# Job order, run-ahead of chunk splits, top-k places and split engines of a hybrid decoder layer laid out anew

**Profile.** One profiled execution on the slowest core, in us unless ns is written; L12 is line 12 of the kernel. 1 busy time (PEld: TensorE's weight loads), 2 busy tenths in 40 slices (PEclk: granted clock), 3 DMA queues, 4 the chain that ended last, 5 costly groups with the idle time before them and its releaser, 6 DMA issues.

```text
span 455.0 us, 6064 instructions; the slowest of 8 cores (446.8 to 455.0 us)
## 1 busy us (share of the span) xinstructions
PE 421.4 (93%) x2376; PEld 357.5 (79%) x2378; DVE 331.2 (73%) x401; ACT 219.6 (48%) x288; POOL 158.6 (35%) x119
## 2 busy tenths in 40 slices
PE   7684996999999999999999999999998999997796
PEld 3463885887888889999999999898786778866554
DVE  3865569634567689799997999979437848697841
ACT  2684663262647976231246412331638346596300
POOL 2280620139410213343233439375400542326220
PEclk9996996999999999999999999999999999999899
DMA  7966683060124151020345054532172063594101
GB/s 209 302 212 204 191 292 119 0 232 0 48 91 140 48 179 53 1 94 1 123 161 179 1 202 168 182 101 90 46 252 73 1 198 126 181 319 148 46 1 46
DMA packets 16782, 57.59 MB, mean 127 GB/s; under 512 B 1905, under 2 KB 1905, under 8 KB 16753
## 3 DMA queue, kind: packets, MB, share of 16 engines
q1 hardware_dynamic: 16754, 57.21, 37.7%
HBM read 56.67 MB, written 0.52 MB: 126 GB/s over the span
## 4 chain that ended last, share of the span: by engine, by line
PE 77%; DVE 13%; ACT 4%; DMA 3%; issue 2%; SPq 0%; ACTq 0%; DVEq 0%
PE pj L1259 21%; PE pj L1260 20%; PE pj L1261 20%; PE px L1404 3%; DVE w_lo L951 3%; PE px L1626 2%; DMA raw<-in_w 2%; PE pj L1412 2%; PE px L1451 2%; PE px L1581 1%; DVE w_hi L945 1%; DVE score L1000 1%; DVE m L999 1%; DVE k_low L1224 1%; PE px L1477 1%
## 5 line engine op out<-in xcount | busy, mean ns | idle before, releaser
L598 POOL TENSOR_TENSOR w_lo<-raw,w_hi 128x1024 fp32r<-128x1024 f32 x43 | 110.2, 2583 | 184.4 <-DVE w_hi L945 140.0
L1259 PE MATMUL pj<-w_hi,h_hi 128*128 128x256 f32 (+1 forms) x358 | 116.3, 325 | 5.9 <-DVE h_lo L935 4.4
L1261 PE MATMUL pj<-w_hi,h_lo 128*128 128x256 f32 (+1 forms) x358 | 113.7, 318 | 0.0
L1260 PE MATMUL pj<-w_lo,h_hi 128*128 128x256 f32 (+1 forms) x358 | 113.7, 317 | 0.0
L1259 PEld LDWEIGHTS pj<-w_hi,h_hi 128*128 128x128 f32 x358 | 69.0, 193 | 11.5 <-issue 5.1
L951 DVE TENSOR_TENSOR w_lo<-raw,w_hi 128x1024 fp32r<-128x1024 f32 x48 | 66.8, 1412 | 11.1 <-ACT w_hi L706 10.2
L1261 PEld LDWEIGHTS pj<-w_hi,h_lo 128*128 128x128 f32 x358 | 69.1, 193 | 4.5
L1260 PEld LDWEIGHTS pj<-w_lo,h_hi 128*128 128x128 f32 x358 | 69.2, 193 | 4.1 <-issue 0.2
L706 ACT ACTIVATE w_hi<-raw 128x1024 fp32r<-128x1024 f32 x51 | 52.0, 1054 | 32.1 <-DMA raw<-in_w 30.4
L1259 PE MATMUL pj<-h_hi,w_hi 128*128 128x512 f32 x144 | 58.0, 403 | 0.3 <-issue 0.3
L1260 PE MATMUL pj<-h_lo,w_hi 128*128 128x512 f32 x144 | 56.8, 394 | 0.0
(11 more groups left out here) (256 smaller groups left out, 694.2 us busy)
## 6 DMA issues: line engine op xcount, KB each, us to landing
raw<-in_w SPq DMA_DIRECT2D x91, 512.0 KB, 4.5
xt<-in_x SPq DMA_DIRECT2D x8, 512.0 KB, 5.2
h_raw<-in_w SPq DMA_DIRECT2D x6, 512.0 KB, 6.4
xt<-in_mem SPq DMA_DIRECT2D x2, 512.0 KB, 10.3
xo<-in_x SPq DMA_DIRECT2D x1, 512.0 KB, 3.2
out<-xo SPq DMA_DIRECT2D x2, 256.0 KB, 2.1
params<-in_params SPq DMA_DIRECT2D x1, 42.5 KB, 12.4
gains<-in_gains SPq DMA_DIRECT2D x1, 8.0 KB
```

Source lines behind the costliest of these rows:

```text
L598: pool.tensor_tensor(lo_of(c), raw_of(c), hi_of(c).bitcast(F32), ALU.subtract).then_inc(sem("w_lo_pool"), 1)
L1259: pe.matmul(o, a_hi, b_hi, start=first, stop=False)
L1260: pe.matmul(o, a_hi, b_lo, start=False, stop=False)
L1261: return pe.matmul(o, a_lo, b_hi, start=False, stop=last)
```

**Timings so far.**

| | before |
|---|---|
| median of 3 runs | 456.49 us (456.44 to 457.43) |
| the profiled execution's own time | 456.72 us |
| span of its slowest core | 455.0 us (8 cores: 446.8 to 455.0) |
| TensorE busy (matmuls) | 421.4 us, 93% |
| VectorE busy | 331.2 us, 73% |
| ScalarE busy | 219.6 us, 48% |
| GpSimd busy | 158.6 us, 35% |
| high part: VectorE / ScalarE, mean of one | 0.794 / 1.054 us |
| low part: VectorE / GpSimd, mean of one | 1.412 / 2.583 us |
| mean granted TensorE clock of the slowest core | 0.981 |
| copy and subtraction of one half of the merge | 0.61 and 0.70 us |
| longest wait of TensorE, for a `w_lo` of VectorE | 6.2 us |

**Task.**

```python
h = rms_norm(x, norm_in)
proj = h @ w_in
(qa, ka, va, za, qi, ki, wi, qb, fb, ib, gb, qc, zc, gates) = jnp.split(proj, offsets, axis=-1)
# A: indexer scores, causal top-k (256), attention over the kept keys, ALiBi
rel = jnp.einsum('bthd,bsd->bths', qi, ki)
score = jnp.einsum('bths,bth->bts', relu(rel), wi) * IDX_SCALE
oa = attention(rms_norm(qa), rms_norm(ka), va, top_k(score, 256)) * silu(za)
# B: gated linear recurrence: S_t = diag(f_t) S_{t-1} + (1 - f_t) outer i_t
ob = rms_norm(hgrn2_recurrence(silu(qb), fb, ib, lb)) * silu(gb)
# C: cross-attention into 256 memory tokens
kc, vc = jnp.split(rms_norm(mem) @ w_mem_kv, 2, axis=-1)
oc = memory_attention(rms_norm(qc), rms_norm(kc), vc) * silu(zc)
ys = jnp.einsum('bsnc,ncd->bsnd', jnp.stack([oa, ob, oc], axis=2), w_branch)
merged = jnp.einsum('bsnd,bsnd->bsd', sigmoid(gates), ys)
return x + merged @ w_out
```

**Modification.** The order of the timeline's steps changes: the memory jobs and `bounds` come at other places among the row tiles, the parts of jobs `ib` and `va` in another order, `("job", "ka", 3)` ahead of `("attend", 4)`, and `("mturn", 1)` ahead of `("job", "wo", 0)`. So do the numbers in `LAG`, `FILL` and `TOPK_AT`. `HI_DVE` goes from 42 chunks to 34, `LO_DVE` from 53 to 55. `WARM` has the same entries in another order. No operation is added or removed.

```diff
--- before.py
+++ after.py
-LO_DVE = {0, 1, 2, 7, 8, 9, 12, 13, 14, 15, 16, 17, 18, 19, 20, 28, 29, 30, 31, 32, 33, 34, 35, 36, 37, 39, 41, 42,
-          43, 44, 48, 51, 52, 56, 58, 61, 68, 69, 70, 72, 74, 77, 80, 81, 82, 84, 85, 86, 87, 92, 93, 94, 95}
-HI_DVE = {0, 1, 4, 8, 10, 16, 17, 18, 20, 21, 24, 28, 35, 37, 39, 42, 45, 48, 52, 53, 56, 58, 59, 60, 62, 67, 68, 69,
-          71, 72, 74, 75, 76, 78, 79, 83, 88, 89, 92, 93, 95, 96}
+LO_DVE = {0, 2, 3, 7, 9, 11, 12, 15, 16, 17, 19, 20, 21, 28, 29, 30, 32, 33, 34, 35, 37, 38, 40, 41, 43, 45, 46, 48,
+          52, 56, 59, 60, 61, 63, 64, 65, 66, 67, 68, 70, 72, 74, 75, 76, 78, 80, 81, 82, 83, 84, 85, 86, 87, 92, 95}
+HI_DVE = {0, 1, 5, 7, 8, 9, 11, 15, 16, 18, 20, 25, 26, 34, 37, 45, 48, 49, 51, 56, 63, 65, 66, 67, 68, 69, 71, 72, 75,
+          80, 81, 83, 88, 89}
-LAG = {"br": 2, "fb": 2, "ka": 3, ("br", (0, 0)): -12, ("br", (1, 0)): 2, ("br", (1, 1)): 2, ("br", (2, 0)): 8,
-       ("br", (2, 1)): 2, ("bra", 0): 2, ("fb", 0): 0, ("fb", 1): 1, ("fb", 2): -25, ("fb", 3): 2,
-       ("gate", (0, 0)): -1, ("gate", (1, 0)): 2, ("gate", (1, 1)): -2, ("gate", (2, 0)): -1, ("gate", (2, 1)): -7,
...
+LAG = {"br": 2, "fb": 2, "ka": 3, ("br", (1, 0)): 3, ("br", (1, 1)): 3, ("br", (2, 0)): 7, ("br", (2, 1)): -3,
+       ("bra", 0): 23, ("fb", 0): 12, ("fb", 1): -32, ("fb", 2): -2, ("fb", 3): 5, ("gate", (0, 0)): 0,
+       ("gate", (0, 1)): 5, ("gate", (1, 0)): 1, ("gate", (1, 1)): -16, ("gate", (2, 0)): -1, ("gate", (2, 1)): -40,
...
-WARM = {("exp", 7): 3, ("pt", 7): 3, ("aturn", 3): 4, ("bra", 3): 3, ("mturn", 0): 3, ("wo", 0): 4, ("wo", 1): 2}
-
-FILL = {"aturn": 4, "bo": 3, "bturn": 8, "clog": 9, "cpt": 7, "cpv": 2, "cturn": 6, "exp": 10, "index": 7, "kmean": 3,
-        "kturn": 4, "level": 10, "mturn": 1, "pt": 2, "qaturn": 12, "qbturn": 3, "rows": 5, "state": 2, "turnq": 4,
-        ("aturn", 0): 5, ("aturn", 1): 0, ("aturn", 2): 4, ("aturn", 3): 48, ("bturn", 1): 3, ("bturn", 2): 7,
-        ("exp", -1): 14, ("exp", 0): 19, ("exp", 1): 9, ("exp", 2): 0, ("exp", 3): 18, ("exp", 4): 0, ("exp", 5): 25,
-        ("exp", 6): 44, ("exp", 7): 48, ("index", 0): 1, ("index", 1): 0, ("index", 2): 4, ("index", 3): 2,
-        ("index", 4): 16, ("index", 5): 0, ("index", 6): 15, ("index", 7): 11, ("kmean", 0): 7, ("kmean", 1): 0,
-        ("kmean", 2): 4, ("kmean", 3): 9, ("kturn", 0): 0, ("kturn", 1): 4, ("kturn", 2): 8, ("kturn", 3): 1,
-        ("level", -1): 23, ("level", 0): 21, ("level", 1): 28, ("level", 2): 13, ("level", 3): 11, ("level", 4): 44,
-        ("level", 5): 40, ("level", 6): 7, ("mturn", 0): 47, ("mturn", 1): 33, ("pt", -1): 23, ("pt", 0): 27,
-        ("pt", 1): 7, ("pt", 2): 1, ("pt", 3): 2, ("pt", 4): 1, ("pt", 5): 0, ("pt", 6): 32, ("pt", 7): 48,
-        ("rows", 0): 48, ("rows", 1): 41, ("rows", 2): 0, ("rows", 3): 48, ("rows", 4): 23, ("rows", 5): 11,
-        ("rows", 6): 41, ("rows", 7): 31, ("rows", 8): 48, ("rows", 9): 2}
-
+WARM = {("aturn", 3): 4, ("bra", 3): 3, ("exp", 7): 3, ("mturn", 0): 3, ("pt", 7): 3, ("wo", 0): 4, ("wo", 1): 2}
+
+FILL = {"aturn": 4, "bo": 3, "bturn": 8, "clog": 8, "cpt": 10, "cpv": 2, "cturn": 6, "exp": 10, "index": 7, "kmean": 3,
+        "kturn": 4, "level": 10, "mturn": 1, "pt": 2, "qaturn": 0, "qbturn": 3, "rows": 5, "state": 1, "turnq": 4,
+        ("aturn", 0): 0, ("aturn", 1): 0, ("aturn", 2): 8, ("aturn", 3): 31, ("bturn", 1): 4, ("bturn", 2): 7,
+        ("exp", -1): 15, ("exp", 0): 27, ("exp", 1): 9, ("exp", 2): 0, ("exp", 3): 18, ("exp", 4): 0, ("exp", 5): 35,
+        ("exp", 6): 38, ("exp", 7): 34, ("index", 0): 1, ("index", 1): 0, ("index", 2): 4, ("index", 3): 3,
+        ("index", 4): 11, ("index", 5): 0, ("index", 6): 8, ("index", 7): 8, ("kmean", 0): 2, ("kmean", 1): 0,
+        ("kmean", 2): 5, ("kmean", 3): 5, ("kturn", 0): 0, ("kturn", 1): 9, ("kturn", 2): 8, ("kturn", 3): 1,
+        ("level", -1): 16, ("level", 0): 19, ("level", 1): 16, ("level", 2): 4, ("level", 3): 28, ("level", 4): 46,
+        ("level", 5): 48, ("level", 6): 39, ("mturn", 0): 8, ("mturn", 1): 6, ("pt", -1): 27, ("pt", 0): 0,
+        ("pt", 1): 7, ("pt", 2): 2, ("pt", 3): 2, ("pt", 4): 3, ("pt", 5): 11, ("pt", 6): 15, ("pt", 7): 47,
+        ("rows", 0): 2, ("rows", 1): 8, ("rows", 2): 0, ("rows", 3): 45, ("rows", 4): 6, ("rows", 5): 10,
+        ("rows", 6): 34, ("rows", 7): 37, ("rows", 8): 8, ("rows", 9): 3}
+
-TOPK_AT = {"br": 1, "ib": 0.5, "level": 1, "positions": 0.5, ("attend", -1): 0, ("attend", 0): 1, ("attend", 1): 4,
-           ("attend", 2): 2, ("attend", 3): 0.5, ("attend", 4): 1.5, ("attend", 5): 0.5, ("attend", 6): 0.5,
-           ("attend", 7): 0, ("aturn", 0): 2, ("aturn", 1): 0.5, ("aturn", 2): 4, ("aturn", 3): 3, ("bounds",): 2,
-           ("bturn", 2): 1.5, ("clog",): 1, ("cpt",): 1, ("cpv",): 1.5, ("cturn",): 2, ("decay", 0): 1,
-           ("decay", 1): 0, ("decay", 2): 0, ("decay", 3): 1, ("decay_exp", 0): 0, ("decay_exp", 1): 1.5,
...
+TOPK_AT = {"br": 1, "ib": 0.5, "level": 1, "positions": 0.5, ("attend", -1): 1, ("attend", 0): 3, ("attend", 1): 1.5,
+           ("attend", 2): 1, ("attend", 3): 4, ("attend", 5): 0.5, ("attend", 6): 1, ("attend", 7): 1, ("aturn", 0): 2,
+           ("aturn", 1): 3, ("aturn", 3): 0.5, ("bounds",): 2, ("bturn", 1): 2, ("bturn", 2): 2, ("clog",): 4,
+           ("cpt",): 2, ("cpv",): 1, ("decay", 0): 2, ("decay", 2): 1, ("decay_exp", 0): 1, ("decay_exp", 1): 4,
+           ("decay_exp", 3): 2, ("index", 1): 1, ("index", 2): 1.5, ("index", 3): 3, ("index", 4): 4,
...
 def timeline():
 
     return [
-        ("rows", 0), ("mask", 0), ("rows", 1), ("rows", 2), ("rows", 3), ("job", "qc", 0), ("mask", 1), ("rows", 4),
-        ("job", "kc", 0), ("job", "kc", 1), ("rows", 5), ("rows", 6), ("rows", 7), ("job", "vc", 0), ("rows", 8),
-        ("job", "vc", 1), ("mask", 2), ("rows", 9), ("bounds",), ("job", "qi", 0), ("cturn",), ("mask", 3),
-        ("mask", 4), ("clog",), ("job", "ki", 0), ("cpt",), ("job", "zc", 0), ("cpv",), ("job", "wi", 0), ("mask", 5),
-        ("turnq",), ("bturn", 2), ("index", 0), ("index", 1), ("mask", 6), ("index", 2), ("index", 3),
-        ("job", "fb", 0), ("decay", 0), ("index", 4), ("decay_exp", 0), ("index", 5), ("index", 6), ("job", "fb", 1),
-        ("index", 7), ("decay", 1), ("job", "qb", 0), ("decay_exp", 1), ("job", "fb", 2), ("decay", 2),
-        ("job", "fb", 3), ("kturn", 0), ("causal",), ("decay_exp", 2), ("decay", 3), ("kturn", 1), ("kturn", 2),
-        ("job", "gb", 0), ("decay_exp", 3), ("job", "ib", (0, 3)), ("job", "ib", (0, 0)), ("qbturn",), ("level", -1),
-        ("job", "ib", (0, 5)), ("job", "ib", (0, 6)), ("kturn", 3), ("job", "ib", (0, 1)), ("level", 0),
-        ("job", "ib", (0, 2)), ("job", "ib", (1, 0)), ("job", "ib", (0, 7)), ("level", 1), ("level", 2),
-        ("job", "ib", (0, 4)), ("job", "ib", (1, 6)), ("level", 3), ("job", "ib", (1, 1)), ("level", 4),
-        ("job", "ib", (1, 3)), ("level", 5), ("job", "ib", (1, 5)), ("job", "ib", (1, 2)), ("job", "ib", (1, 4)),
-        ("job", "ib", (1, 7)), ("level", 6), ("state",), ("bo",), ("job", "qa", 0), ("job", "za", 0),
-        ("job", "va", (0, 1)), ("job", "va", (0, 2)), ("job", "va", (0, 0)), ("bturn", 1), ("job", "va", (0, 6)),
-        ("job", "va", (0, 7)), ("job", "va", (0, 4)), ("job", "gate", (2, 0)), ("job", "va", (0, 5)),
-        ("job", "va", (0, 3)), ("positions",), ("job", "br", (2, 0)), ("job", "va", (1, 0)), ("job", "va", (1, 3)),
-        ("job", "va", (1, 1)), ("job", "va", (1, 2)), ("position_rows",), ("job", "gate", (2, 1)),
-        ("job", "va", (1, 6)), ("job", "va", (1, 5)), ("job", "va", (1, 7)), ("job", "va", (1, 4)),
-        ("job", "br", (2, 1)), ("qaturn",), ("job", "ka", 0), ("kmean", 0), ("kother", 0), ("attend", -1),
-        ("job", "ka", 1), ("attend", 0), ("job", "gate", (1, 0)), ("kmean", 1), ("kother", 1), ("attend", 1),
-        ("job", "br", (1, 0)), ("attend", 2), ("job", "ka", 2), ("aturn", 0), ("kmean", 2), ("kother", 2),
-        ("job", "gate", (1, 1)), ("attend", 3), ("job", "br", (1, 1)), ("attend", 4), ("aturn", 1), ("job", "ka", 3),
-        ("kmean", 3), ("job", "gate", (0, 0)), ("kother", 3), ("attend", 5), ("attend", 6), ("job", "gate", (0, 1)),
-        ("aturn", 2), ("attend", 7), ("aturn", 3), ("job", "bra", 0), ("mturn", 0), ("job", "wo", 0), ("mturn", 1),
-        ("job", "wo", 1),
+        ("rows", 0), ("mask", 0), ("rows", 1), ("rows", 2), ("rows", 3), ("job", "qc", 0), ("rows", 4),
+        ("job", "kc", 1), ("job", "kc", 0), ("job", "vc", 0), ("rows", 5), ("bounds",), ("rows", 6), ("mask", 1),
+        ("rows", 7), ("job", "vc", 1), ("rows", 8), ("job", "qi", 0), ("rows", 9), ("cturn",), ("mask", 2), ("clog",),
+        ("mask", 3), ("job", "ki", 0), ("cpt",), ("mask", 4), ("job", "zc", 0), ("cpv",), ("turnq",), ("bturn", 2),
+        ("job", "wi", 0), ("index", 0), ("index", 1), ("mask", 5), ("job", "fb", 0), ("index", 2), ("index", 3),
```

(33 more changed lines are left out.)

**After the run.** The edit cost 5.1% of the run time.

The changed kernel took 478.21 us (median of 5 runs, 476.08 to 480.34) against 456.49 us before (5 runs, 455.32 to 457.43). The ratio is 1.0509, 95% interval 1.0479 to 1.054: slower by 5%. The comparison leaves out runs in which one die is slowed against the other, and the three that it keeps here have a low clock on cores of both dies.

A forecast was written before the change was run, and what follows sets the result against it. The prediction took TensorE to bound the kernel and subtracted gains at the start, the last key block and the merge: 456.5 - 2.5 - 1 - 0.7 = 452.3 us. It predicted 452.5 us, range 447.5 to 458.5.

The forecast's parts named there:

- TensorE bounds the kernel, only idle time and clock can move.: Whole kernel: TensorE busy 421.4 of 455.0 us with unchanged matmuls; only 33.6 us idle and lower-clock time can move.
- its rival at 460 us: Packed middle: late low parts cause one or two stalls like the 6.2 us w_lo wait, plus clock fall; slower 0.20.
- The start pulls the release of the DMA queue forward by 3.8 us, worth 2.5.: Start: chunk 1's low part on GpSimd and a shorter first fill release weight transfers earlier; transfers queue, so 2.5 us counted.
- The last key block is read earlier, 1 us: Near the end: last key block's projection read ahead of the fifth head, where TensorE idles 3.5 of 20 us; gain 1.
- the second half of the merge is covered, 0.7 us: End: second merge half turned before the output projection's last steps, which cover its copy and subtraction; gain 0.7 us.

**Why the prediction was wrong.**

**The main cause.** The changed kernel took 478.2 us and not 456.5 because its new start brings a long stretch in which some cores get a granted TensorE clock of at most 0.81 (of 2.4 GHz). In the profiled run it is cores 6 and 7, from 38 to 198 us. It comes on one to four pairs of cores in 8 of 9 runs, where the kernel before had it in at most 7 of 50 (a run is counted when a core's mean clock is under 0.935; the kept traces show the stretch itself in two runs). The time is that of the slowest core, so one pair is enough. In its one run without that stretch, on another chip, the changed kernel took 462.2 us. So about 16 of the 21.7 us are the clock, and about 5 the new start itself (462.2 against 457.3 us beside it), an estimate that rests on that one run. With the whole start put back and the rest of the change kept, the kernel took 456.4 us, ratio 1.0008, and 1 of 10 runs had the stretch. With the start of the change alone in the kernel before it took 477.8 us, 3 of 4 runs with it, and the kernel before beside it none of 7.

**"TensorE bounds the kernel, only idle time and clock can move."** This is right, and the clock was the larger of the two. The prediction named it, then put it at nothing in its sum without a reason: the sum holds idle time alone, and the clock comes up only beside the stalls of its rival at 460 us. By size this is the step that failed most, 16 us against a forecast gain of 4.2. On the two cores at 0.81 the clock's share grew from 0.6 to 20.7 us between 90 and 320 us, in the very stretch that it had put aside.

**"The start pulls the release of the DMA queue forward by 3.8 us, worth 2.5."** This is the first step that failed. The prediction held that an earlier first matmul and fewer matmuls ahead of the second row tile move the turn of the fourth row tile, which releases the weight transfers. The first matmul did come 1.2 us earlier and the second row tile's turn about 4 us earlier, as forecast. But the queue waits for the fourth row tile, and that was turned at 29.9 us. VectorE goes in order, and the change gave it the high part of chunk 5, which lands at 23.3 us, ahead of the scaling of the third row tile; before, it had chunk 4 there, which landed at 20.6, and ScalarE had chunk 5. The weights were issued at 32.2 us and not at 28.0. TensorE idled ahead of both row tiles, and its clock fell to 1.2 GHz. The prediction followed one edit along the chain and not the engine sets of the chunks next to it. With the high part of chunk 4 back on VectorE and that of chunk 5 on ScalarE, the changed kernel took 456.3 to 459.8 us in its runs without 0.81. So most of the 5 us goes with this swap, by runs on two chips, and only together with the rest of the new start: the same swap alone in the kernel before cost 1.8 us.

Two more sizes in this step were off. With the swap undone, the fourth row tile was turned at 24.9 to 26.5 us, against 26.0 to 28.3 in the kernel before, so the earlier start was worth about 1 us there and not 3.8. And the landing of the weights hardly followed their issue: in the changed kernel they were issued 4.2 us later and landed 0.8 us later (39.2 against 38.4 us), since the transfer took 6.95 us and not 10.43. So 5 us cannot be read off that one transfer. Nor is it the early fall to 1.2 GHz: with useless matmuls in TensorE's waits for the third and fourth row tile the clock's share from 24 to 50 us was 1.4 us and not 4.1, and the kernel still took 463.0 and 462.5 us (medians on two chips), with the fourth row tile as late as in the changed kernel.

**"The last key block is read earlier, 1 us" and "the second half of the merge is covered, 0.7 us".** The first mechanism missed: the block was ready at 417.4 us and not at 413.2 (on the same core, whose span grew by 3 us), behind low parts on VectorE. The second held: waits for the merge's low part went from 1.6 us to 0.6. Idle time from 400 us on fell from 10.5 to 9.4 us, 1.1 of the 1.7 forecast. It did not shorten the kernel. With the old start put back in the changed kernel the time was 456.4 us: idle time between 320 and 400 us was 3.6 us and not 2.7, and the clock's share from 90 us on about 4.4 us and not 2.0.

**"A late low part in the packed middle, 460 us."** This was the prediction's way to a slower kernel, and the kernel was slower by another way. Between 90 and 320 us the undisturbed cores idle 1.2 us, as before (1.3).

**What stays open** is why this start sets off 0.81. TensorE's idle time ahead of the third and fourth row tile is suspected and not shown. For it speaks that with that time covered by matmuls of no use 1 of 8 runs had 0.81, though on the one chip where the changed kernel ran beside it, it was 1 of 4 against 3 of 4. Against it speaks that with chunks 4 and 5 put back the pair that fell to 0.81 had idled only 2.7 and 1.5 us between 24 and 30 us, and 8 of 12 runs had it. With that idle time kept in full, 10 runs with the block of work behind the fourth row tile changed, and 4 with the first two blocks put back, had none of the pairs at 0.90 to 0.92, on a chip where the changed kernel did not run. 0.81 does not need the wait for chunk 5, nor a fall of the pair's own clock (one pair went from 1.00 to 0.81). In both traces that have it, it set in on both cores of the pair together, within 1 us of the moment when TensorE ran out of work (at 38 and 33 us). That many cores resume dense matmuls at once is another guess. The edit meant to break up that block cut it into 6 and 12 matmuls without a pause between them, so it did not test this.

The Trainium skill, page "TensorE: Matmul & The Clock Gate", section "Part 1: The HAM clock gate", describes a peak-current limiter that takes a whole die to 13/16 of the clock, 1.95 GHz, once three of its cores run dense matmuls, and holds it while the load lasts. The level agrees: 0.81 in the windows. The extent does not: in the profiled run cores 6 and 7 had it while cores 4 and 5 of the same die had mean clocks of 0.981 and 0.974, and it ended at 198 us with TensorE of core 6 busy 4.00 us of 4. Here the measurement decides.

**What to carry to other kernels.**

When the time is that of the slowest of eight cores, compare every core's clock and span before explaining a loss by the schedule, and count in how many runs the clock fails: a rearrangement that moves TensorE's idle time by less than 1 us (31.0 to 31.6 us on the undisturbed cores) can still be 16 us slower. Compare counts only between kernels that ran on the same chip. In an in-order engine, a wait for a late transfer holds up all that stands behind it; when a schedule hands out work by chunk numbers, look at which transfer each engine now waits for just ahead of the work on the critical path.

**What the hardware showed that I had not expected.**

- The granted clock has a third lasting value, 0.81, set on pairs of cores. It capped the clock for about 160 us in two kernels (38 to 198 us, 33 to 191 us), with falls to 0.50 inside, and ended under full load.
- It can begin from 1.00, with no fall of that pair's clock before it, and set in on both cores of a pair at once.
- How often it comes depends on the kernel's start: 8 of 9 runs of the changed kernel, 3 of 4 with its start alone, 1 of 10 with the old start put back, at most 7 of 50 of the kernel before. A pair can also be slowed more than this: in one run of the kernel before, of 506.76 us, cores 2 and 3 had a mean clock of 0.81 over the whole span.
